# Another order of residual additions and panel splits at the end of both mixers

## What was changed

On VectorE only panel 35 is split ahead of the first additions; the additions of pairs 0 and 1 then follow one another, the split of panel 36 moves behind them, that of panel 37 behind pair 2 and that of panel 38 behind pair 3, at the very end. On ScalarE the high parts of panels 35 to 37 stay where they were (ahead of the squares of pairs 0 to 2), and that of panel 38 moves from ahead of the last two squares to behind them. No instruction is added or removed.

```diff
--- before.py
+++ after.py
@@ -632,7 +632,9 @@
                 nc.scalar.activation(h_hi[SEQ][:, HEADS:2 * HEADS, :], m["or"], ACT.Copy).then_inc(S("ret_hi"), 1)
                 splits(32, 35)
                 for g in squares_out(f"wout{l}", SEQ, G0[f"wout{l}"]):
-                    splits(35 + g, 36 + g)
+                    if g < 3:
+                        splits(35 + g, 36 + g)
+                splits(38, 39)
 
             for l, ff in enumerate(("dense", "moe")):
                 if runs(f"win{l}"):
@@ -1153,9 +1155,10 @@
                 nc.vector.tensor_tensor(h_lo[SEQ][:, HEADS:2 * HEADS, :], m["or"], h_hi[SEQ][:, HEADS:2 * HEADS, :].bitcast(F32),
                                         ALU.subtract).then_inc(S("ret_ready"), 1)
                 splits(32, 35)
+                splits(35, 36)
                 for g in range(4):
-                    splits(35 + g, 36 + g)
                     if g >= 2:
+                        splits(34 + g, 35 + g)
                         add_squares(SEQ, g - 1, SET0[f"wout{l}"])
                     for k in range(2):
                         dve.wait_ge(panel_used, USED0 + p + 28 + (4 + g if g < 3 else 7 + k))
```

## The program it belongs to

```python
def hybrid_mixer(h, ...):
    ...                                  # o_g: gated linear attention, o_r: retention
    o = jnp.concatenate([o_g, o_r], axis=-1).astype(h.dtype)
    return o @ w_out                     # 256 x 1024 times 1024 x 1024

def first_block(x, c, ...):
    for layer in range(DEPTH):           # DEPTH = 2
        ...
        x = x + g1 * hybrid_mixer(h, ...)
        h = rms_norm(x, norm_ffn_g[layer]) * (1.0 + sc2) + sh2
        if layer % 2 == 0:
            y = swiglu(h, ffn_w1[i], ffn_w3[i], ffn_w2[i])
        else:
            y = moe_swiglu(h, router_w[i], moe_w1[i], moe_w3[i], moe_w2[i])
        x = x + g2 * y
```

## The kernel as it stood

| | |
|---|---|
| time, median of 3 | 3164.26 us (3154.2 to 3165.06) |
| the profiled execution's own time | 3167.77 us |
| its span in the profile | 3165.9 us |
| mean granted TensorE clock | 0.968 of full speed |
| PE (TensorE matmul) busy | 3006.1 us, 95% |
| DVE (VectorE) busy | 1953.3 us, 62% |
| ACT (ScalarE) busy | 1251.7 us, 40% |
| PE on the chain that ended last | 86% |
| DVE, ACT on that chain | 7%, 3% |

### Profiler output for the unedited kernel

How to read it: one execution, slowest core, us unless ns; L and a number is a source line. 1 busy time by engine, 2 the same in 40 slices (tenths; PEclk the granted TensorE clock), 3 DMA queues, 4 the chain that set the end, 5 groups by cost and what they waited for, 6 DMA issues and landing times.

```text
span 3165.9 us, 49168 instructions
## 1 busy us (share of the span) xinstructions
PE 3006.1 (95%) x18428; PEld 2652.4 (84%) x18428; DVE 1953.3 (62%) x2651; ACT 1251.7 (40%) x1595; POOL 118.1 (4%) x227
## 2 busy tenths in 40 slices
PE   4979999899999999989999999999999999878999
PEld 3779998799999999978888787888888888763899
DVE  6867778466666666657667445664656655444555
ACT  3445454444444444453232423423243232312544
POOL 0101000000000000000000000000000000000000
PEclk9989999899999999989999999999999999877999
DMA  7658756266555566535545222443534434110355
GB/s 272 229 195 282 257 191 222 91 207 204 189 200 196 196 207 203 189 112 177 176 149 172 87 90 94 146 160 122 161 102 164 154 131 152 54 34 0 129 192 168
DMA packets 118697, 510.82 MB, mean 161 GB/s; under 512 B 12848, under 2 KB 16304, under 8 KB 118336
## 3 DMA queue, kind: packets, MB, share of 16 engines
q1 hardware_dynamic: 83936, 381.99, 36.1%
q0 software_dynamic: 32112, 117.45, 11.2%
q10 hardware_dynamic: 2544, 9.96, 0.8%
HBM read 508.31 MB, written 1.05 MB: 161 GB/s over the span
## 4 chain that ended last, share of the span: by engine, by line
PE 86%; DVE 7%; ACT 3%; issue 2%; DMA 2%; ACTq 0%; DVEq 0%; POOLq 0%
PE PS L1431 23%; PE PS L1433 23%; PE PS L1432 23%; PE PS L1526 3%; PE PS L1530 3%; PE PS L1527 3%; DVE wlo L778 1%; ACT whi L443 1%; DMA ada_first<-in_adastream 1%; PE PS L1442 1%; PE PS L1456 1%; PE PS L1888 1%; PE PS L1887 1%; DMA ada<-in_adastream 1%; PE PS L1476 1%
## 5 line engine op out<-in xcount | busy, mean ns | idle before, releaser
L778 DVE TENSOR_TENSOR wlo<-raw,whi 128x1408 fp32r<-128x1408 f32 (+1 forms) x556 | 844.0, 1540 | 322.3 <-ACT whi L443 320.7
L443 ACT ACTIVATE whi<-raw 128x1408 fp32r<-128x1408 f32 (+1 forms) x556 | 725.9, 1312 | 761.2 <-PE PS L1433 677.1
L1431 PE MATMUL PS<-h_hi,whi 128*128 128x256 f32 (+1 forms) x3136 | 1002.8, 320 | 7.3 <-DVE stage_b L1089 3.4
L1432 PE MATMUL PS<-h_lo,whi 128*128 128x256 f32 (+1 forms) x3136 | 1001.3, 319 | 0.0
L1433 PE MATMUL PS<-h_hi,wlo 128*128 128x256 f32 (+1 forms) x3136 | 1001.2, 319 | 0.0
L1431 PEld LDWEIGHTS PS<-h_hi,whi 128*128 128x128 f32 x3136 | 594.7, 190 | 56.9 <-issue 4.5
L1433 PEld LDWEIGHTS PS<-h_hi,wlo 128*128 128x128 f32 x3136 | 594.6, 190 | 47.1
L1432 PEld LDWEIGHTS PS<-h_lo,whi 128*128 128x128 f32 x3136 | 594.6, 190 | 47.0
L1431 PE MATMUL PS<-hid_hi,whi 128*128 128x256 f32 (+1 forms) x1584 | 506.7, 320 | 0.0
L1433 PE MATMUL PS<-hid_hi,wlo 128*128 128x256 f32 (+1 forms) x1584 | 506.7, 320 | 0.0
L1432 PE MATMUL PS<-hid_lo,whi 128*128 128x256 f32 (+1 forms) x1584 | 506.7, 320 | 0.0
(11 more groups left out here) (314 smaller groups left out, 2631.3 us busy)
## 6 DMA issues: line engine op xcount, KB each, us to landing
raw<-in_wstream SPq DMA_DIRECT2D x436, 704.0 KB, 5.1
ada<-in_adastream POOLq DMA_DIRECT2D x222, 512.0 KB, 4.5
raw<-in_wstream SPq DMA_DIRECT2D x120, 512.0 KB, 3.9
ada_first<-in_adastream ACTq DMA_DIRECT2D x6, 1536.0 KB, 23.1
con<-in_consts SPq DMA_DIRECT2D x1, 1032.0 KB, 18.3
X<-in_xT SPq DMA_DIRECT2D x1, 1024.0 KB, 13.9
X<-in_ctxT SPq DMA_DIRECT2D x1, 1024.0 KB, 5.8
cond<-in_c_rows POOLq DMA_DIRECT2D x1, 1024.0 KB, 5.9
```

The source lines that it names most:

```text
L443: nc.scalar.activation(whi[:, q % SLOTS, 0:n], raw[:, q % SLOTS, 0:n], ACT.Copy).then_inc(hi_split, 1)
L778: nc.vector.tensor_tensor(wlo[:, q % SLOTS, 0:n], raw[:, q % SLOTS, 0:n], whi[:, q % SLOTS, 0:n].bitcast(F32), ALU.subtract).then_inc(lo_s ...
L1431: mm(o, left[0], right[0], start=start, stop=False)
L1432: mm(o, left[0], right[1], start=False, stop=False)
```

## Measured

Change in run time: -0.38%.

| | before | after |
|---|---|---|
| median time (15 runs each) | 3163.69 us | 3150.59 us |
| ratio after to before | | 0.9962 (95% interval 0.995 to 0.9973) |
| span of the profiled execution | 3165.9 us | 3148.9 us |
| mean granted TensorE clock | 0.968 | 0.969 |

The change made the kernel faster by about 12 us (0.0038 of 3163.69; 8.5 to 15.8 us by the interval), which is inside the bound of half a per cent. One of the 15 executions of the changed kernel fell in a slow state and took 5871.63 us, at a granted clock of 1.000; the ratio leaves it out, and its cause is not known.

What follows compares the result with a forecast made beforehand. TensorE was taken to bound nearly the whole kernel, except at the end of each mixer. Gains of 7.6 us in each of two mixers, 15.2 us, less about 1 us for the clock, gave 3150 us, between 3143 and 3157.

Steps and rivals of the forecast that it cites:

- a serial loop: End of each mixer: squares and panel splits on ScalarE and VectorE delay the additions, leaving TensorE idle for 6.48 us.
- the split of panel 38, now at the very end: Norm of mixer 0: 1.36 us on ScalarE, then 1.62 us on VectorE, limit it; L814 at about 220.8 us.
- the step that missed: First products after the norm: a lower granted clock may reach into them, taking about 1 us off the gain.
- The forecast of 7.6 us for each mixer: Mixer 0: L829 starts near 223.1 instead of 230.74 us, 7.6 us gained, and as much in mixer 1.
- The step from VectorE's second operation of the norm to its first product with `X`: L814 to L829 in the norm: shrinks from 3.12 to about 2.3 us, about 1 us having been TensorE's filler matmuls.
- The chance of more than half a per cent: Whole kernel: 0.42 for faster, against 0.56 within 0.5% and 0.02 slower.
- the strongest way to a slower kernel: Behind the mixers: panel 38's late split and the clock dip eat all the gain, about 3168 us; chance of slower 0.02.

## Looking back

### Why the prediction was right, and the step of it that was not

The forecast was 3150 us, between 3143 and 3157; 3150.59 us were measured.

**What bounded the end of a mixer.** The prediction said that TensorE stood idle for 6.48 us there because ScalarE and VectorE ran a serial loop: add a pair, square it, split the high part of a panel that the feed-forward stage needs, split its low part, and only then add the next pair. This held and is the main cause of the gain. With the splits out of the loop the first sum of the norm came 10.12 us after the low split of panel 35 instead of 16.55 us: 6.43 us of the 8.13 us by which the stretch to the first feed-forward product got shorter. With only panel 38's split moved the sum came at 13.75 us, with only those of panels 36 and 37 moved at 12.19 us; each split in the loop adds its share, and neither part does it alone. What remains of the wait is TensorE's own: its sums now follow its last product.

**What limits afterwards.** It said that the split of panel 38, now at the very end, would hold up the norm, with VectorE's second step of it 14.2 us behind the low split of panel 35 (220.8 less 206.56). It came at 14.20 us (222.14 less 207.94). That this split is the cause was shown by giving ScalarE its old order back: the norm then took 5.51 us instead of 7.13 in mixer 0.

**The clock: the step that missed.** The prediction took about 1 us off the gain for a dip of the granted clock that would reach into the first products of the next stage. The dip at the seam did not move, it went away: with no idle time ahead of the sums the clock was 1.00 over eight microseconds from the first sum, against 0.50 before, and that is a gain. In the first products behind mixer 0, up to 300 us, it was 1.00 in both kernels. The routing behind mixer 1 ran mostly at 0.50 in both (587 to 606 us before, 574 to 589 after), and took 23.21 us instead of 24.81 (first router product to first expert product), so nothing was lost there either.

Keeping the old order, but filling TensorE's wait with 22 products whose results nobody reads (fillers), shortened the norm from 8.83 to 5.52 us, 3.31 us, with the wait itself left as it was. The sum for mixer 0 is therefore: wait -6.43, clock -3.31, late split of panel 38 +1.61 (7.13 less 5.52), together -8.13 us; for mixer 1 -6.45, -3.31 and +1.61, together -8.15 us.

The terms hold in this order only: at the lower clock the late split costs nothing (with it alone moved, the broadcast still came 6.53 us behind the first sum, as before), because TensorE's slow sums end later than the split; its 1.6 us appear once the clock stays up. In mixer 1 the third term is the remainder, as giving ScalarE its old order brought only 0.75 us there: the clock fell in that norm. The forecast of 7.6 us for each mixer had counted a small part of this under another name, the 1 us for which TensorE was still busy with filler products when the broadcast was ready to start. The step from VectorE's second operation of the norm to its first product with `X` took 3.12 us before and was forecast at 2.3; it took 1.85 us, the broadcast itself being shorter (0.70 us instead of 1.06 us). These 0.45 us are nearly all of the 0.5 us by which the gain of each stretch was forecast too small.

The Trainium skill, "TensorE: Matmul & The Clock Gate", section "What's actually happening", says that the slow clock is the default and that activity lifts it. The trace agrees: 0.50, which is 1.2 GHz, behind 6.48 us without products, and 1.00, 2.4 GHz, behind none. One norm of a further run, without idle time ahead of it, does not fit so simply, as the last section tells.

**From the stretches to the time.** 15.2 us less 1 us for the clock were forecast. The two stretches gave 16.3 us; the measured ratio of 0.9962 is 12 us, with an interval of 8.5 to 15.8 us. So the 16.3 us of the stretches lie just above the interval; why the time shows less stays open. The profiled executions differ by 17.0 us, but not by the stretches alone: the expert stage was 6.2 us shorter after the change, and everything behind it 5.5 us longer. The forecast of 3150 us came within 1 us of the median, and that closeness is partly luck: the seams gave 2 us more than its net 14.2 us, and the time shows less than the seams. The chance of more than half a per cent was put a little under even, for a sum that lay right below that bound; the result was within half a per cent.

**The other side.** The late split of panel 38 was named as the strongest way to a slower kernel. It does act, but with 1.6 us in each mixer against 9.7 us of wait and clock gained, and the dip of the clock that was to join it did not come.

### What to carry to other kernels

Look for a short idle time of the busiest engine at the seam of two stages, and read the in-order queues of the helping engines backwards from it: work for the next stage that stands between two links of a chain adds its turn (here 1.36 us on ScalarE and 1.62 us on VectorE) at each link; with one such turn taken out the norm's first sum came 2.80 us earlier. Move it behind the chain's last link, but on each engine by itself: the high split could stay early in ScalarE's idle time, and moving it as well cost 1.6 us in mixer 0. This is what the Trainium skill, "Perfetto Trace Analysis", section "Optimization Strategy", advises: find the gaps of the engine in the regime at hand, then what blocks it; the trace agrees, with a seam of 6.48 us in a kernel whose TensorE was busy for 95%. Price an idle time of TensorE together with the clock behind it: here 3.3 us on top of 6.4 us.

### What the runs showed of the hardware that was not expected

The clock also fell behind gaps much shorter than 6.48 us. With the splits of panels 36 and 37 alone moved, behind 1.99 us of idle time, the first four sums still took 0.58 us and the fillers after them ran at the lower level; with the old order and 12 fillers in TensorE's wait the same happened in a wait with two gaps of 1.24 and 2.18 us around 2.94 us of fillers. With 22 fillers, behind a single gap of 1.23 us and then work without pause, it stayed up. No length of a gap decides this alone, though: with the whole change a gap of 1.60 us ahead of the broadcast in mixer 0 left the clock up, and with the change made on VectorE alone it fell in mixer 1 without any gap ahead of the sums (the ten fillers there took 2.07 us, 1.36 in mixer 0). What decides it stays open.

At a granted clock of 1.00 TensorE's pace still differs between executions and between stages of the same code. The same 100 us of the expert stage (first bracket: PE matmuls) before, after, and with the old order and 22 fillers, and last a stretch of the dense stage in the kernel before:

```profile
710.00:810.00 100.00, 100.00 (x836) 100.00 (x835) 64.20 (x76) 48.24 (x56) 1.59 (x3) 1.00 0.59 196
```

```profile
710.00:810.00 100.00, 100.00 (x845) 100.00 (x844) 63.66 (x76) 48.82 (x57) 1.58 (x3) 1.00 0.61 204
```

```profile
710.00:810.00 100.00, 100.00 (x855) 100.00 (x854) 64.45 (x78) 51.09 (x61) 1.59 (x3) 1.00 0.62 206
```

```profile
300.00:400.00 100.00, 100.00 (x855) 100.00 (x854) 75.14 (x97) 48.20 (x56) 8.98 (x17) 1.00 0.79 270
```

That is one product of 256 columns in some 119.6, 118.3 and 117.0 ns (100 us over the count, which takes in those cut by an edge), and 117.0 ns in the dense stage of the very execution that needed 119.6 in its expert stage. The other runs had one of the same counts, give or take one, in this stretch of the expert stage: 845 with only panel 38's split moved and with the change on VectorE alone, 854 with only those of panels 36 and 37 moved, 855 with 12 fillers. The whole expert stage, to the final norm of the first block, took 766.7 us (609.73 to 1376.4), 760.5 us (593.42 to 1353.9) and 753.3 us (606.66 to 1360.0). This spread is as large as the gain, so a profiled pair of spans can't size it, and it may also be what sets the timed ratios 4 to 6 us off the stretches; the stretches at the seam, which repeat to 0.1 us in the wait of both mixers, can. What sets the pace stays open. The kernel before alone had the slowest one, in its one profiled execution, so it is not ruled out that what happens at the seam sets the pace of the stage behind it and that part of the timed gain came that way. The Trainium skill, "TensorE: Matmul & The Clock Gate", section "Wait — 56ns, not 53.3ns?", gives the columns over 2.4 GHz and about 2.5 ns more for back-to-back products; by that page an estimate for 256 columns is 109.2 ns. The trace differs: in none of these stretches was it below 117.0 ns, with fp32r products that each have a weight load beside them (854 loads to 855 products), and the measurement decides.
